# Reordering the router's preparation between the attention mixer and the first experts

**Profile.** How to read it: one execution, slowest core, us unless ns; L and a number is a source line. 1 busy time by engine, 2 the same in 40 slices (tenths; PEclk the granted TensorE clock), 3 DMA queues, 4 the chain that set the end, 5 groups by cost and what they waited for, 6 DMA issues and landing times.

```text
span 821.6 us, 10356 instructions
## 1 busy us (share of the span) xinstructions
PE 773.1 (94%) x3922; PEld 367.6 (45%) x3922; DVE 256.9 (31%) x649; ACT 251.0 (31%) x602; POOL 101.5 (12%) x170
## 2 busy tenths in 40 slices
PE   8999999989999999999987988999999999796987
PEld 7544544545555654333333333399434333232332
DVE  1011517575646364111110101365531111111015
ACT  5311346454444532122111211275212112111112
POOL 3000000000000000122431004040111111101011
PEclk9999999999999999999997999999999999899999
DMA  7899216123000589999999999999999999999997
GB/s 263 234 254 367 104 39 243 52 103 103 1 1 1 209 307 391 410 419 420 415 421 419 419 414 415 404 417 420 414 391 418 418 419 420 421 418 419 415 386 293
DMA packets 80410, 256.62 MB, mean 312 GB/s; under 512 B 26834, under 2 KB 28626, under 8 KB 61929
## 3 DMA queue, kind: packets, MB, share of 16 engines
q1 hardware_dynamic: 71720, 240.13, 75.2%
q0 software_dynamic: 8640, 15.83, 5.1%
HBM read 245.36 MB, written 26.21 MB: 331 GB/s over the span
## 4 chain that ended last, share of the span: by engine, by line
PE 79%; DMA 9%; SPq 3%; DVE 3%; issue 2%; ACT 2%; POOLq 0%; DVEq 0%
PE ps L2255 23%; PE ps L1930 12%; PE ps L2272 11%; PE ps L2095 7%; PE ps L2249 4%; PE ps L2005 3%; DMA w_pair<-in_w_exp_up_dram 3%; DMA rest<-in_w_exp_down_dram 3%; SPq L538 3%; PE ps L2155 3%; PE ps L2017 2%; PE ps L2164 2%; PE ps L1912 2%; PE ps L2458 2%; PE ps L2202 2%
## 5 line engine op out<-in xcount | busy, mean ns | idle before, releaser
L2255 PE MATMUL ps<-w_pair,tmp 128*64 128x512 f32 x704 | 166.6, 624 | 17.5 <-issue 11.8
L2255 PEld LDWEIGHTS ps<-w_pair,tmp 128*64 128x64 f32 x704 | 52.5, 143 | 113.0 <-issue 106.4
L1930 PE MATMUL ps<-w_pair,norm 128*128 128x512 f32 (+1 forms) x256 | 98.8, 545 | 0.8 <-ACT norm L996 0.4
L1310 DVE TENSOR_TENSOR tmp<-tmp,ps 128x256 f32<-128x256 f32 x32 | 13.5, 421 | 249.1 <-ACT tmp L1166 249.1
L1166 ACT ACTIVATE tmp<-ps 128x256 f32<-128x256 f32 x32 | 12.3, 383 | 221.4 <-PE ps L2255 221.4
L2255 PE MATMUL ps<-norm,tmp 128*64 128x512 f32 x320 | 70.9, 595 | 1.7 <-ACT tmp L1161 1.7
L2272 PE MATMUL ps<-w_pair,tmp 128*64 128x512 f32 x296 | 69.9, 598 | 2.0 <-ACT tmp L1169 2.0
L1930 PEld LDWEIGHTS ps<-w_pair,norm 128*128 128x128 f32 x256 | 48.2, 190 | 48.0 <-issue 44.6
L843 POOL DMA_INDIRECT expert_rows<-tmp x30 | 30.1, 1003 | 285.4 <-DVE tmp L1765 249.8
L837 POOL DMA_INDIRECT tmp<-norm_rows,tmp x30 | 31.0, 1032 | 220.8 <-DVE tmp L1683 173.4
L1765 DVE COPY tmp<-ps 128x512 f32<-128x512 f32 x30 | 20.7, 691 | 91.0 <-PE ps L2272 91.0
(11 more groups left out here) (290 smaller groups left out, 899.4 us busy)
## 6 DMA issues: line engine op xcount, KB each, us to landing
w_pair<-in_w_exp_gate_dram SPq DMA_DIRECT2D x36, 1024.0 KB, 20.0
w_pair<-in_w_exp_up_dram SPq DMA_DIRECT2D x36, 1024.0 KB, 21.7
w_pair<-in_w_exp_down_dram SPq DMA_DIRECT2D x32, 1024.0 KB, 21.2
rest<-in_w_exp_down_dram SPq DMA_DIRECT2D x22, 1024.0 KB, 21.3
norm<-in_w_exp_up_dram SPq DMA_DIRECT2D x20, 1024.0 KB, 18.3
norm<-in_w_exp_gate_dram SPq DMA_DIRECT2D x20, 1024.0 KB, 15.8
w_pair<-in_w_in_dram SPq DMA_DIRECT2D x4, 2048.0 KB, 15.4
w_pair<-in_w_exp_gate_dram SPq DMA_DIRECT2D x16, 512.0 KB, 7.4
```

The source lines that it names most:

```text
L1930: ins = mm(bank(4 + i % 4)[:, 0:n], xT[:, k, b * P:(b + 1) * P], w[:, k, :], start=(k == 0), stop=(k == KD - 1))
L2255: ins = mm(o[64 * a:64 * a + 64, :], xgT[:, k, 64 * a:64 * a + 64], gu[w][:, a, :, k * FE:(k + 1) * FE], start=(k == 0), stop=(k == KD - 1))
```

**Old kernel.**

| what | before |
|---|---|
| median of three runs | 823.32 us (823.01 to 823.33) |
| profiled execution, its own time | 823.32 us |
| its span | 821.6 us |
| TensorE busy | 773.1 us, 94% |
| VectorE, ScalarE busy | 256.9, 251.0 us |
| DMA over the span | 256.62 MB, mean 312 GB/s |
| DMA share and rate, 273 to 282 us | 0.77, 291 GB/s |
| DMA share and rate, 282 to 294 us | 0.77, 265 GB/s |
| DMA share and rate, 294 to 306 us | 0.91, 325 GB/s |
| TensorE busy, 420 to 560 us | 125.70 of 140 us |

**Task.**

```
x = x + concat([ya, yb]) @ w_out            # mixer of layer 0; yb is the attention
xn = rms_norm(x, ffn_norm)
lg = xn @ w_rg + b_rg                       # 4 expert groups, the best one is taken
le = xn @ w_re + b_re                       # 8 experts in it, the best two are taken
for each expert: h = silu(xn @ w_gate) * (xn @ w_up);  y += (h * weight) @ w_down
x = x + y
```

**Modification.** In layer 0 the raw rows of block 0 are transposed after the attention loop instead of inside its last unit, and each of blocks 1 and 2 keeps its place relative to the projection and logits but for block 1, which moves behind the first half of the eighth projection. Blocks 0, 1 and 2 use banks 4, 0, 4 instead of 0, 4, 0. ScalarE copies out block 2's raw rows ahead of the squares of blocks 1 and 2 and of all norm rows. VectorE does the seventh residual add one unit earlier in program order and awaits the roots of blocks 1 and 2 after block 2's copy. SyncE queues the stores of three blocks of norm rows ahead of the second gate and up load of expert pair 1.

```diff
         def raw_bank(l, b):
-            return (0, 4, 0, 6)[b] if l == 0 else (6, 6, 6, 2)[b]
+            return (4, 0, 4, 6)[b] if l == 0 else (6, 6, 6, 2)[b]
...
-                store_rows(0)
-                store_rows(1)
+                for b in range(NB - 1):
+                    store_rows(b)
                 if l == 0:
                     sp.wait_ge(s_op, 2 * NB)
                     load_gate_up(0, 1, 1)
-                store_rows(2)
-                if l == 0:
                     sp.wait_ge(s_st, 16 * (NB - 1))
...
             raw_out(0, 0)
             square(1, 0, xs0[:, 0, :])
             raw_out(0, 1)
+            root(1, 0)
+            raw_out(0, 2)
             square(1, 1, xs0[:, 1, :])
-            root(1, 0)
             root(1, 1)
             rows(1, 0)
+            rows(1, 1)
             square(1, 2, xs0[:, 2, :])
             root(1, 2)
-            rows(1, 1)
-            raw_out(0, 2)
             rows(1, 2)
...
-                if n == 31:
+                if n == 30:
                     mixer_add(6)
...
             raw_out(0, 0)
+            presets()
             raw_out(0, 1)
-            presets()
             rroot(1, 0)
-            rroot(1, 1)
             pick(0, [0])
             mixer_add(7)
             raw_out(0, 2)
+            rroot(1, 1)
             rroot(1, 2)
             pick(0, [1])
...
-                if n == 31:
-                    raw_rows(0, 0)
...
+            raw_rows(0, 0)
+            out_proj(7, 0, 4)
             raw_rows(0, 1)
-            out_proj(7, 0, 4)
             logits(0, 0)
```

**Effect.** The kernel now needs 0.63% more time.

| what | before | after |
|---|---|---|
| median of six runs each | 823.33 us (822.04 to 823.82) | 828.63 us (827.38 to 830.48) |
| ratio, 95% interval | 1 | 1.0063 (1.0051 to 1.0075) |
| profiled execution, its own time | 823.32 us | 827.2 us |
| its span | 821.6 us | 825.4 us |
| TensorE busy | 773.1 us | 772.8 us |

The kernel is slower by 5.3 us in the medians. The profiled execution, at 827.2 us, is faster than all six timed runs of the changed kernel and shows 3.9 us of it. All 18 executions of it on record lie between 827.06 and 830.48 us, with a median of 827.89, which is 4.6 us above the kernel before. Work and bytes are the same, and TensorE's mean granted clock is no lower (0.984 against 0.981); the loss is waiting.

The account below looks back on a forecast made before the run. The prediction took TensorE to set the pace from the last attention unit to the experts, with a full DMA behind it and no slack in either. It summed 823.3 + 4 and predicted 827.4 us, range 825.0 to 829.6.

Parts of the forecast that it names:

- the seventh add ahead of the last rescaling: VectorE, end of attention: the add takes 0.69 us, so TensorE's last transposes slip from 269.20 to about 270.3 us.
- a hole of 0.9 us: TensorE, last attention unit: block 0's raw-row transposes no longer fill the time while ScalarE copies out probabilities, 0.9 us.
- the copy of block 2's raw rows: ScalarE, before squares and norm rows: input arrives about 285.3 instead of 283.32 us; ranks at 295.7, 3.7 us late.
- the DMA would then idle some 8 us: DMA around the row stores, beginning near 288.7 us: idles some 8 us, should be late by 3 to 5 us.
- the lateness goes through to the end: Behind the ranks: DMA share 1.03, TensorE busy 112.75 of 114 us, so neither can take up a late start.
- The way to the other side: Third store lands sooner, loads run gapless, TensorE's delay is absorbed after 420 us: 822.5 us; faster given 0.04.
- The sum: Whole kernel: 823.3 us before plus 4 us of delay; predicted 827.4 us.
- The delay of the ranks: Ranks of blocks 0 to 2, before the experts: from 292.00 to 295.7 us, 3.7 us late.

**Why the prediction was right, and where it was off.**

The main cause of the 5.3 us: the new orders of work on TensorE, ScalarE and VectorE put waits on the path to the first experts of layer 0 and start the row stores 9 us later, while the DMA and TensorE behind them have no slack. In the 50 us around the change the DMA moves 13.60 instead of 15.30 MB, 4.1 us at 415 GB/s, and the first expert matmul starts at 309.79 instead of 306.29 us. With TensorE's order put back alone (and with it the seventh residual add on VectorE) the kernel stays 1.9 us above the kernel before, with ScalarE's and VectorE's order put back alone 2.4 us. With all of these put back, so that only the new store order is left, it takes 823.86 against 823.72 us, the same.

- That the seventh add ahead of the last rescaling would push the last transposes to about 270.3 us: they started at 270.45, after a wait of 0.95 us for the rescaling (the trace ran 0.3 us late ahead of that). Right.
- That moving the transposes of block 0's raw rows behind the values would leave a hole of 0.9 us: the trace after shows 0.90 us of idle for ScalarE's copy of the probabilities. Right.
- That ScalarE would stand in front of the copy of block 2's raw rows and delay everything queued behind it: it idled 3.90 us, copied at 285.52 us (forecast 285.3), the third block's root was taken up by VectorE at 290.95 (291.3), the ranks, which count the tokens per expert, started at 295.33 (295.7) and the stores at 288.54 (288.7). Right.
- That the DMA would then idle some 8 us and be late by 3 to 5 us, much like TensorE: from 282 to 289 us it moved 2 GB/s, where it had moved 308, and by 320 us it was 4.1 us short. Right.
- That the lateness goes through to the end because neither the DMA nor TensorE has slack: right, but more tightly coupled than put. The forecast read the missing slack off one stretch of the kernel before, in which both are nearly full, and only set the two latenesses side by side, both near 4 us. The runs show that a delay put on either one alone ends in 3 to 4 us, since it makes the other late. With every engine's order as before and only the stores held back until 289 us, the first expert matmul started 0.5 us later than in the kernel before, but the gathered rows of the second pair came late, TensorE waited 3.88 us for them and then ran at half its clock (0.50 from 318 to 320 us), and the kernel took 3.8 us longer. With only TensorE held back by 16 unused matmuls, 3.4 us of work, the DMA ran at 215 instead of 392 GB/s from 310 to 320 us, and the kernel took 3.2 us longer. Putting the 2 MB load ahead of the stores in the changed kernel filled the early DMA hole (360 instead of 170 GB/s from 285 to 295 us) and still left the kernel 3.9 us slower than before, as the DMA then waited for work that TensorE and the stores release.
- The way to the other side, TensorE's delay being absorbed where it waits for weights after 420 us: it did not happen. TensorE is busy 124.90 us between 420 and 560 us against 125.70 before, so it waits there as long as it did. The weights are late too: a load of down weights that went out at 420.74 us before goes out at 425.02.
- The sum was too small: 4 us against 5.3 us in the medians (4.2 to 6.2 by the interval) and 4.6 over all 18 executions of the changed kernel. The delay of the ranks, put at 3.7 us, measured 3.5. One term is missing that the trace shows: the store of block 3's norm rows took 8.39 us to land, about 7.2 before, the gather behind it took 6.42, and TensorE waited 0.80 us for it at 317.44 us, so that it was 4.4 us late at the second expert pair. The profiled execution shows 3.9 us in all; why the executions of one kernel spread from 827.06 to 830.48 us is open.

How the 5.3 us split among the parts can't be told exactly: undoing either half wins back 3.4 or 2.9 us, in sum more than there is, though by no more than the intervals of the times. No run kept one of the two, TensorE or the DMA, on time to 320 us while the other was late, so which of them sets the end is not shown; that each drags the other along is the finding.

**What to carry to other kernels.**

A copy that frees the next step should not stand in an in-order queue ahead of work that is already ready: here 3.90 us of idle ScalarE in front of one copy moved three stores, two picks and, queued behind the stores, a 2 MB load. Where a full DMA stream and a dense engine feed each other, through loads released by progress and gathers queued behind loads, look for slack on both sides ahead of the seam. A delay on one side can cost nearly its whole length (3.4 us of unused matmuls on TensorE cost 3.2 us), and moving one load 8 us earlier won little (0.6 to 1.3 us) while the releases behind it stayed late.

**What was not expected of the hardware.**

The store of block 3's rows, 0.5 MB, took about 7.2 us from issue to landing in the kernel before, 8.39 us in the changed kernel and 10.97 us in the kernel before with its stores held back, though the last two issue the queue in the same order. With the gather of 6.4 to 6.9 us behind it, it was 16 to 19 us from the issue of the store to the matmuls that use the rows. And a DMA that looked backed up ran dry at once: with 16 unused matmuls ahead of the experts it was 0.98 of its time busy from 295 to 310 us, but its next loads came 4 us later than before, and from 310 to 315 us it moved 114 GB/s.
